# Sixteen half units of the second layer's modulation: read behind the softmax steps of attention instead of in the first expert layer

**Trace summary.** How to read it: one execution, slowest core, us unless ns; L and a number is a source line. 1 busy time by engine, 2 the same in 40 slices (tenths; PEclk the granted TensorE clock), 3 DMA queues, 4 the chain that set the end, 5 groups by cost and what they waited for, 6 DMA issues and landing times. The chain is left out here.

```text
span 3301.4 us, 32809 instructions
## 1 busy us (share of the span) xinstructions
PE 3014.8 (91%) x12672; PEld 2352.8 (71%) x12672; DVE 2072.5 (63%) x2409; ACT 1258.4 (38%) x1480; POOL 416.7 (13%) x125
## 2 busy tenths in 40 slices
PE   6897888879788779999999998999989999989998
PEld 5435766658566657777777876888868777868887
DVE  7566699968788836997465745566036566456631
ACT  4542477633111025875212233444132222344421
POOL 0201000024100010000000000444400000024442
PEclk8898899989888789999899999999989999999999
DMA  6114499922100023995321222222323222222222
GB/s 237 39 64 178 161 412 412 363 80 89 31 19 20 8 77 128 365 359 200 109 90 64 91 88 78 101 101 90 102 96 102 66 88 89 90 81 98 102 91 82
DMA packets 90141, 424.12 MB, mean 128 GB/s; under 512 B 10103, under 2 KB 15351, under 8 KB 62744
## 3 DMA queue, kind: packets, MB, share of 16 engines
q1 hardware_dynamic: 85400, 388.73, 32.5%
q10 hardware_dynamic: 4608, 33.56, 2.5%
HBM read 420.15 MB, written 2.10 MB: 128 GB/s over the span
## 5 line engine op out<-in xcount | busy, mean ns | idle before, releaser
L220 PE MATMUL psum<-h_high,weights_low 128*128 128x512 f32 x1856 | 735.9, 397 | 22.1 <-DVE h_low L339 8.6
L221 PE MATMUL psum<-h_high,weights_high 128*128 128x512 f32 x1856 | 730.0, 393 | 0.0
L222 PE MATMUL psum<-h_low,weights_high 128*128 128x512 f32 x1856 | 729.1, 393 | 0.0
L183 POOL TENSOR_TENSOR weights_low<-weights_raw,weights_high 128x2048 fp32r<-128x2048 f32 x84 | 392.4, 4671 | 2296.5 <-ACT weights_high L179 2296.5
L179 ACT ACTIVATE weights_high<-weights_raw 128x2048 fp32r<-128x2048 f32 x166 | 317.7, 1914 | 804.5 <-PE psum L222 768.6
L220 PEld LDWEIGHTS psum<-h_high,weights_low 128*128 128x128 f32 x1856 | 353.1, 190 | 108.3 <-issue 32.0
L221 PEld LDWEIGHTS psum<-h_high,weights_high 128*128 128x128 f32 x1856 | 353.4, 190 | 74.6 <-issue 1.4
L222 PEld LDWEIGHTS psum<-h_low,weights_high 128*128 128x128 f32 x1856 | 353.1, 190 | 74.7
L339 DVE TENSOR_TENSOR weights_low<-weights_raw,weights_high 128x2048 fp32r<-128x2048 f32 x82 | 188.0, 2293 | 316.9 <-ACT weights_high L179 316.9
L1577 DVE TENSOR_TENSOR weights_low<-more_raw,weights_high 128x1024 fp32r<-128x1024 f32 x168 | 202.8, 1229 | 14.6 <-ACT weights_high L1196 9.5
L2592 DVE SCALAR_TENSOR_TENSOR ff_tiles<-psum,params,ff_tiles 128x510 f32<-128x510 f32 (+1 forms) x176 | 123.8, 745 | 134.7 <-ACT ff_tiles L2570 128.8
(11 more groups left out here) (431 smaller groups left out, 4831.7 us busy)
## 6 DMA issues: line engine op xcount, KB each, us to landing
weights_raw<-in_moe SPq DMA_DIRECT2D x168, 512.0 KB, 6.1
more_raw<-in_moe SPq DMA_DIRECT2D x168, 512.0 KB, 6.2
weights_raw<-in_w_mix SPq DMA_DIRECT2D x76, 1024.0 KB, 4.9
weights_raw<-in_w_ffn SPq DMA_DIRECT2D x66, 1024.0 KB, 4.9
mod_weights<-in_ada_w ACTq DMA_DIRECT2D x32, 1024.0 KB, 8.1
weights_raw<-in_hy_w_in SPq DMA_DIRECT2D x12, 1024.0 KB, 4.8
mod_weights<-in_ada_w SPq DMA_DIRECT2D x8, 1024.0 KB, 22.8
mod_weights<-in_ada_w SPq DMA_DIRECT2D x16, 512.0 KB, 3.6
```

The costliest lines, as they stand in the source:

```text
L183: self.nc.gpsimd.tensor_tensor(self.low[:, g % 2, :], self.raw[:, g % 2, :], self.high[:, g % 2, :].bitcast(F32), ALU.subtract).then_inc(s ...
L220: nc.tensor.matmul(out, w[1], rhs[0], start=start, stop=False)
L221: nc.tensor.matmul(out, w[0], rhs[0], start=False, stop=False)
L222: return nc.tensor.matmul(out, w[0], rhs[1], start=False, stop=stop)
```

**Starting point.**

| what | value |
|---|---|
| time, median of 3 (lowest to highest) | 3303.98 us (3300.82 to 3306.21) |
| the profiled execution's own time | 3303.2 us |
| its span | 3301.4 us |
| TensorE matmul busy | 3014.8 us, 91% |
| VectorE busy | 2072.5 us, 63% |
| ScalarE busy | 1258.4 us, 38% |
| mean granted TensorE clock | 0.95 |
| attention's 512 KB transfers of ada_w, x16, from issue to landing | 3.6 us (median) |
| the expert layers' 512 KB weight transfers, x336, from issue to landing | 6.1 and 6.2 us (medians) |

**Reference program.**

```python
c_act = jax.nn.silu(c)                                   # (1, 1024)
for i in range(2):
    mod = c_act @ ada_w[i] + ada_b[i]                    # 1024 -> 6 * 1024, float32
    sh1, sc1, g1, sh2, sc2, g2 = jnp.split(mod, 6, axis=-1)
    h = modulate(rms_norm(x, norm_mix_g[i]), sh1, sc1)
    y = mla_mixer(h, ...) if i == 0 else hyena_mixer(h, ...)
    x = x + g1[:, None, :] * y
    h = modulate(rms_norm(x, norm_ffn_g[i]), sh2, sc2)
    x = x + g2[:, None, :] * hier_moe(h, ...)

def attend(q_blk):                                       # 8 heads, blocks of 128 queries, 512 keys
    s = jnp.einsum('bqhd,bkhd->bhqk', q_blk, k) * scale
    p = jax.nn.softmax(s, axis=-1)
    return jnp.einsum('bhqk,bkhd->bqhd', p, v)

for e in range(16):                                      # hier_moe: a group of 4 experts, then 2 of them
    a = jax.nn.silu(t @ w_gate[e]) * (t @ w_up[e])
    out = out + combine[:, e:e + 1] * (a @ w_down[e])
```

**Modification.** The eight units 0 to 7 of layer 1 (16 half units) are read in attention together with the eight of layer 0, so that each of the 32 steps has a half unit at its end, step 0 included. The first expert layer reads units 8 to 23 of layer 1, one in each of passes 2 to 17. Nothing of the arithmetic changes.

```diff
+MOD_AHEAD = 8
...
+        tiles = [2 * MOD_FIRST + k for k in range(2 * MOD_ATTENTION)] + [MOD_TILES + k for k in range(2 * MOD_AHEAD)]
...
         @block.sync
         def _(sp):
             sp.sem_clear(stale)
-            for k in range(2 * MOD_ATTENTION):
+            for k, tile in enumerate(tiles):
                 if k >= 2:
                     sp.wait_ge(s.mod_read, k - 1)
-                sp.dma_start(W[:, k % 2, :], d.ada_w[MOD_FIRST + k // 2, :, (k % 2) * D:(k % 2 + 1) * D])\
+                sp.dma_start(W[:, k % 2, :], d.ada_w[tile // 2, :, (tile % 2) * D:(tile % 2 + 1) * D])\
                     .then_inc(mod_loaded[k % 2], 16)
...
-                if i % 2 and i < steps:
-                    k = i // 2
+                if i < len(tiles):
+                    k = i
                     dve.wait_ge(mod_loaded[k % 2], 16 * (k // 2 + 1))
                     nc.vector.tensor_tensor_reduce(out=W[:, k % 2, :], in0=W[:, k % 2, :], in1=m.c_act[:, :],
                                                    scale=1.0, scalar=0.0, op0=ALU.mult, op1=ALU.add,
-                                                   accum_out=m.mod[:, 2 * MOD_FIRST + k:2 * MOD_FIRST + k + 1]).then_inc(s.mod_read, 1)
+                                                   accum_out=m.mod[:, tiles[k]:tiles[k] + 1]).then_inc(s.mod_read, 1)
             out(HEADS - 1)
-            dve.wait_ge(s.mod_read, 2 * MOD_ATTENTION)
+            dve.wait_ge(s.mod_read, len(tiles))
...
-                if modulation is not None and 1 <= i <= MOD_UNITS:
+                if modulation is not None and 1 <= i <= MOD_UNITS - MOD_AHEAD:
...
-                if modulation is not None and 2 <= i < MOD_UNITS + 2:
+                if modulation is not None and 2 <= i < MOD_UNITS - MOD_AHEAD + 2:
                     k = i - 2
                     dve.wait_ge(mod_loaded[k % 2], 16 * (k // 2 + 1))
                     for j in range(2):
-                        w_row, t = W[:, k % 2, j * D:(j + 1) * D], MOD_TILES + 2 * k + j
+                        w_row, t = W[:, k % 2, j * D:(j + 1) * D], MOD_TILES + 2 * (MOD_AHEAD + k) + j
...
-                moe(0, d.hy_w_in, d.ada_w[MOD_UNITS:2 * MOD_UNITS, :, :])
+                moe(0, d.hy_w_in, d.ada_w[MOD_UNITS + MOD_AHEAD:2 * MOD_UNITS, :, :])
```

More of the change, by code:

```diff
@@ L1626, in _ @@
             if modulation is not None:
-                dve.wait_ge(s.mod_read, MOD_UNITS)
+                dve.wait_ge(s.mod_read, MOD_UNITS - MOD_AHEAD)
                 modulation_gains(nc, link, m, 1)
```

**After the run.** About level: a run takes 0.37% less time than it did.

| | before | changed |
|---|---|---|
| median of 6 runs each (lowest to highest) | 3301.95 us (3297.83 to 3306.21) | 3287.88 us (3286.93 to 3292.54) |
| ratio, 95% interval | | 0.9963 [0.9953, 0.9973] |
| span of the profiled execution | 3301.4 us | 3286.1 us |

By the ratio the change gains 12.2 us (3301.95 x 0.0037), between 8.9 and 15.5 us.

The account below looks back on a forecast made before the run. VectorE and a flat DMA were named as full in the first expert layer, TensorE as the limit afterwards and in attention. The sum was 3304 - 12 (eight passes) + 3 (attention) = 3295 us, range 3287 to 3303.

Parts of the forecast that it names:

- The limit of the pass before: First expert layer: VectorE without idle time, DMA flat at 412 GB/s, TensorE busy 52.94 of 60 us; 10.2 us a pass.
- VectorE's 20 us: First expert layer: VectorE loses 16 half units of 1.23 us, 20 us, more than the 12 us gained.
- the step to TensorE's limit: First expert layer: TensorE becomes the limit first, so eight passes go from 10.2 to 8.7 us, together 12 us.
- The limit of the pass after: First expert layer without units: TensorE bounds the pass at 8.7 us, by the second expert layer's 265 matmul records in 60 us.
- 3 us for the added half units: Attention: most of VectorE's added 19 us fits into idle time; a cost of 3 us, between 1 and 7, remains.
- three steps without a value product: Attention: TensorE takes about as long as VectorE with a half unit, so no slack; shares the 3 us cost.
- The refill of a place in the tile: Attention: a place of the tile must be refilled in two short steps; shares the 3 us cost.
- The strongest way to a slower kernel: Attention: each of 16 added half units delays the turning by 1.2 us; 19 us against 12, 3311 us; chance of slower 0.06.

**Why the prediction was right.**

- **The cause.** The kernel is faster because eight passes of the first expert layer lost both of two full loads at once: 2.4 us of VectorE and 1 MB of transfers each. That made the layer 11.3 us shorter (480.3 to 469.0 us). With only the expert layer's part of the change the kernel took 3288.6 us against 3299.1 us for the kernel before beside it, a gain of 10.6 us by the ratio; the whole change gained 12.2 [8.9 to 15.5]. With only attention's part it took 3300.5 us against the same 3299.1.
- **The limit of the pass before.** The prediction named VectorE without idle time and the DMA flat at 412 GB/s. Both hold, but its sum priced only VectorE's 20 us and the step to TensorE's limit, and never said that the transfers alone would have held the pass. Each alone is nearly enough: with the transfers of the eight passes kept and VectorE's reads cut to 8 columns the layer lost 9.5 of its 11.3 us of gain again (10.1 us a pass), and with the reads kept and the transfers gone it lost all of it (10.2 us a pass). A row of a busy engine doesn't show which of two full ones binds; here both did.
- **The limit of the pass after.** Forecast was TensorE, at 8.7 us by the second expert layer's rate, so 1.5 us less per pass and 12 us in all. Measured were TensorE at 39.52 of 40 us and 11.3 us in the trace (1.4 us per pass), and 10.6 us with the expert layer's part alone.
- **Attention.** This was the term that was mis-sized: forecast were 3 us for the added half units, between 1 and 7. Four steps took 13.57 us instead of 13.49, 0.5 us over the stage, and at its end the granted TensorE clock fell to half later (0.96 between 240 and 242 us instead of 0.53) and gave that back: the whole stage took 126.0 to 126.2 us in four traces with the added half units and 125.9 and 126.1 in two without, so the price is about 0.1 us, below the forecast's lower bound. The argument was that three steps without a value product have no slack. That is so (VectorE needs 2.59 us where TensorE needs 2.50), but of the lag of 0.09 us a step only 0.08 us per four steps reaches TensorE; the rest is made up during the value product that follows, in which TensorE is busy for 3.4 us without needing VectorE. The refill of a place in the tile was never waited for. The strongest way to a slower kernel, a delay of 1.2 us for each added half unit, didn't happen: TensorE's idle time before the turning rose by 0.5 us.
- **The sum.** 3295 us was forecast, 3288 measured, inside the range of 3287 to 3303 by 0.9 us only; the gain of 9 us that was forecast stands at the low end of the measured 8.9 to 15.5. Of the 7 us, 2.9 are attention's price and 2 the kernel before, which came out at 3302 instead of 3304 over six runs, while the passes gave 0.7 us less than forecast; the rest of some 3 us (7 - 2.9 - 2 + 0.7) lies inside the interval of the gain, 8.9 to 15.5 us. In the profile of before, the stretch from the first scores to the first Silu is 259.1 us, and 256.6 to 256.9 us in five others with the old and the new attention and expert layer, so that single trace makes the gain look like 15 us. That part is scatter between traces and no gain of the change.

**What to carry to other kernels.**

When two engines are full at the same length of a pass, relieving one gives next to nothing (here 0 to 2 of 11 us); count for both what a move takes away, and stop where the third one (here TensorE at 8.7 us) takes over. Work fits almost for nothing into a stage whose limit is elsewhere (here 16 half units of 1.2 us for about 0.1 us) if its small overrun per step meets a longer step before it can add up: look for the idle time of the engine that takes the work, and for how far apart its idle stretches lie. One profile against another has scatter of a few us in stages that nothing changed, so credit a stage only with what its own two marks show.

**What the runs showed of the hardware.**

- One core's transfers ran at 411 to 413 GB/s for more than 200 us and no faster, and waits for them appeared behind it. The Trainium skill, in "HBM Reference" under "Specifications (TRN2)", has a core streaming alone well above its per-core share, at about 425 GB/s, bounded by its 16 DMA engines; the trace agrees in kind, with a DMA share of 1.02 at 412 GB/s.
- One of attention's half units took 3.98 us instead of 1.22, in every kernel with 32 of them. On the changed kernel's timeline it stands beside GpSimd's subtraction of a weight tile:

```profile
147.88 1.22 DVE L948 CUSTOM_DVE_ANT_0 mod_weights<-mod_weights,c_act 128x1024 f32<-128x1024 f32 x1
148.02 5.45 POOL L183 TENSOR_TENSOR weights_low<-weights_raw,weights_high 128x2048 fp32r<-128x2048 f32 x1 [26.68 <-ACT weights_high L179]
...
149.97 0.69 DVE L941 COPY probs_t<-psum 128x512 f32<-128x512 f32 x1
150.57 3.98 DVE L948 CUSTOM_DVE_ANT_0 mod_weights<-mod_weights,c_act 128x1024 f32<-128x1024 f32 x1
...
155.31 0.69 DVE L930 TENSOR_REDUCE top<-psum 128x1 f32<-128x512 f32 x1 [0.75 <-PE psum L890]
```

GpSimd's instruction ends at 153.47 us and the half unit at 154.55, 1.1 us later, which is nearly one undisturbed half unit. The copy out of PSUM at 149.97 us ran beside GpSimd at its usual 0.69 us. The Trainium skill, in "SBUF — State Buffer" under "SBUF: two separate sides", tells of a port pair that goes to whichever starts first, for its whole instruction, when VectorE has two SBUF inputs and GpSimd reads SBUF; the other is blocked. The trace agrees: the half unit at 147.88 us began first and took its usual 1.22 us, while GpSimd's instruction behind it took 5.45 us where the median of its 84 is 4.61. The long half unit cost nothing here, as TensorE was in a value product (149.76 to 153.36 us), and VectorE still waited 0.75 us for the next scores. The cause of the long instruction was read from this timeline and not tested by a run of its own.
